# Moving the code of further turns behind the end of each engine's program

## The edit

The `If` goes. Behind each expert each engine still loads its two numbers and branches, but the branch now leads to a block that stands behind the end of that engine's program, and the next expert's code follows the branch directly. A block of a further turn loads the two numbers again, loops, and jumps back to the expert that follows. At the end of its program each engine jumps over all these blocks. The instructions inside a turn are the same, and so are SP's and GpSimd's programs.

```diff
-        @contextmanager
-        def further_turns(engine, e):
-
-            engine.wait_ge(sem["turns_listed"], 1)
+        branched_at = {}
+
+        def turns_of(engine, e):
             first = engine.value_load(TURNS[0:1, bass.ds(e, 1)], min_val=1, max_val=MAX_TURNS)
             end = engine.value_load(TURNS[0:1, bass.ds(e + 1, 1)], min_val=1, max_val=MAX_TURNS)
-            with engine.If(end > first):
-                with engine.Fori(first, end) as c:
-                    yield c
+            return first, end
+
+        def branch_if_further(engine, name, e):
+
+            engine.wait_ge(sem["turns_listed"], 1)
+            first, end = turns_of(engine, e)
+            branched_at[name, e] = nc.cur_bb
+            engine.br_cond(end > first, f"{name}_further{e}", f"{name}_next{e}")
+            nc.switch_body(f"{name}_next{e}", valid_engines=[engine.engine])
+
+        @contextmanager
+        def further_turns(engine, name, e):
+
+            nc.switch_body(f"{name}_further{e}", parent=branched_at[name, e], valid_engines=[engine.engine])
+            first, end = turns_of(engine, e)
+            with engine.Fori(first, end) as c:
+                yield c
+            engine.br(f"{name}_next{e}")
...
-                        with further_turns(pe, e) as c:
-                            pe.wait_ge(sem["ov_onehot"], c)
-                            transpose_weights(PWF)
...
+                        branch_if_further(pe, "pe", e)
             pe.wait_ge(sem["out_read"], NE + 1)
             combine(PWT[:, 1], OUTe, "y_ready", tell_each=True)
+
+            last_block = nc.cur_bb
+            pe.br("pe_finish")
+            for e in range(NE):
+                k, m = e % 2, 3 * (e % 4)
+                with further_turns(pe, "pe", e) as c:
+                    pe.wait_ge(sem["ov_onehot"], c)
+                    transpose_weights(PWF)
...
+            nc.switch_body("pe_finish", parent=last_block, valid_engines=[pe.engine])
```

More of the change, by code:

```diff
@@ L642, in _ @@
                                                  PS[:, 0, T * h:T * h + T], ACT.Copy).then_inc(sem["hidT_read"], 1)
[L643 to L650, removed]
+                        branch_if_further(act, "act", e)
             for a in range(TT):
@@ L656, in _ @@
                 nc.scalar.activation(rstd3[:, a:a + 1], ss3[:, a:a + 1], ACT.Sqrt).then_inc(sem["rms3_ready"], 1)
+            last_block = nc.cur_bb
+            act.br("act_finish")
+            for e in range(NE):
+                with further_turns(act, "act", e) as c:
+                    act.wait_ge(sem["ov_gather"], c)
+                    nc.scalar.activation(PWTF, PS[:, 0, 0:T], ACT.Copy)
+                    nc.scalar.activation(xeF, PS[:, 1:3, :].rearrange("p b (k t) -> p (b k) t", t=P)[:, :, 0:SLOTS], ACT.Copy).then_inc(sem["ov_copied"], 1)
+                    act.wait_ge(sem["ov_t1"], c)
+                    nc.scalar.activation(sg, t1, ACT.Sigmoid, scale=ALPHA).then_inc(sem["ov_sg"], 1)
+                    act.wait_ge(sem["ov_hidT"], c)
+                    nc.scalar.activation(hidT.rearrange("p q s -> p (q s)"), PS[:, 0, :], ACT.Copy).then_inc(sem["ov_hidTc"], 1)
+            nc.switch_body("act_finish", parent=last_block, valid_engines=[act.engine])
         @block.vector
@@ L994, in _ @@
                         gated_out(OUTe[64 * k:64 * k + 64, :]).then_inc(sem["out_read"], 1)
[L995 to L1015, removed]
+                        branch_if_further(dve, "dve", e)
             gy = GAB_t[:, 2048:4096].rearrange("p (a d) -> p a d", a=TT)
@@ L1028, in _ @@
                                        op0=ALU.mult, op1=ALU.mult).then_inc(sem["result_ready"], 1)
+            last_block = nc.cur_bb
+            dve.br("dve_finish")
+            for e in range(NE):
+                with further_turns(dve, "dve", e) as c:
+                    V.tensor_scalar(POS[:, :, bass.ds(e, 1)], POS[:, :, bass.ds(e, 1)], -float(SLOTS), None, ALU.add).then_inc(sem["ov_place"], 1)
+                    dve.wait_ge(sem["ov_place"], c)
+                    for a in range(TT):
+                        last = V.tensor_tensor(P1F[:, a, 0:SLOTS], iota64, POS[:, a, bass.ds(e, 1)].broadcast_to([P, SLOTS]), ALU.is_equal)
+                    last.then_inc(sem["ov_gathering"], 1)
+                    dve.wait_ge(sem["ov_gathering"], c)
+                    for a in range(TT):
+                        last = V.tensor_tensor(PWF[:, a, 0:SLOTS], P1F[:, a, 0:SLOTS], COMB[:, a, bass.ds(e, 1)].broadcast_to([P, SLOTS]), ALU.mult)
+                    last.then_inc(sem["ov_onehot"], 1)
+                    dve.wait_ge(sem["ov_gate"], c + 1)
+                    V.tensor_scalar(t1, PS[:, 0, :], LIMIT, None, ALU.min).then_inc(sem["ov_t1"], 1)
+                    dve.wait_ge(sem["ov_sg"], c)
+                    V.tensor_tensor(t1, t1, sg, ALU.mult)
+                    dve.wait_ge(sem["ov_up"], c + 1)
+                    V.tensor_scalar(u_sb.rearrange("p (h n) -> p h n", h=2), PS[:, 1:3, 0:T], LIMIT, -LIMIT, ALU.min, ALU.max).then_inc(sem["ov_uread"], 1)
+                    dve.wait_ge(sem["ov_uread"], c)
+                    V.scalar_tensor_tensor(out=hid, in0=u_sb, scalar=1.0, in1=t1, op0=ALU.add, op1=ALU.mult).then_inc(sem["ov_hid"], 1)
+                    dve.wait_ge(sem["ov_down"], c + 1)
+                    gated_out(OUTF[0:64, :]).then_inc(sem["ov_out"], 1)
+            nc.switch_body("dve_finish", parent=last_block, valid_engines=[dve.engine])
         @block.tensor
@@ L1474, in _ @@
             pe.wait_ge(sem["out_read"], NE + 1)
             combine(PWT[:, 1], OUTe, "y_ready", tell_each=True)
+            last_block = nc.cur_bb
+            pe.br("pe_finish")
+            for e in range(NE):
+                k, m = e % 2, 3 * (e % 4)
+                with further_turns(pe, "pe", e) as c:
+                    pe.wait_ge(sem["ov_onehot"], c)
+                    transpose_weights(PWF)
+                    gather(P1F, "ov_gather")
+                    pe.wait_ge(sem["ov_copied"], c)
+                    project("gate", m % 4, xeF, 0, 0, 512, "ov_gate", sel=k)
+                    project("up", (m + 1) % 4, xeF, 1, 0, T, None, sel=k)
+                    project("up", (m + 1) % 4, xeF, 2, T, T, "ov_up", sel=k)
+                    pe.wait_ge(sem["ov_hid"], c)
+                    transpose_hidden(0)
+                    transpose_hidden(1).then_inc(sem["ov_hidT"], 1)
+                    pe.wait_ge(sem["ov_hidTc"], c)
+                    pe.wait_ge(sem["out_read"], e + 2)
+                    down((m + 2) % 4, (0, 1, 2, 3), "ov_down")
+                    pe.wait_ge(sem["ov_out"], c)
+                    combine(PWTF, OUTF, "ov_comb")
```

## The computation

```
logits = h @ router_w + router_b
top_v, top_i = top_k(logits, 4);  comb = softmax weights at top_i, else 0     # (256, 32)
for e in range(32):
    gt  = minimum(h @ w_gate[e] + b_gate[e], 7)
    up  = clip(h @ w_up[e] + b_up[e], -7, 7)
    hid = (up + 1) * gt * sigmoid(1.702 * gt)
    y  += comb[:, e:e+1] * (hid @ w_down[e] + b_down[e])
x = rms_norm(x + gate2 * y)
```

## Where the time went without the edit

| what | value |
|---|---|
| median of three runs | 1464.71 us |
| profiled execution | 1459.56 us, span 1457.7 us |
| PE busy | 1297.5 us (89%), granted clock 0.962 in the mean |
| DVE, ACT, POOL busy | 355.0, 141.1, 69.8 us |
| DMA queue q1 (all weights) | 461.82 MB, 81.7% of 16 engines |
| chain that ended last | PE 87%, issue 7%, ACT 2%, DVE 2%, DMA 1% |

### Profiler output for the unedited kernel

The page is one execution under the profiler, slowest core; times in us unless marked ns, Lnnn a source line. Parts: engine busy times, 40 slices in busy tenths (PEclk is TensorE's granted clock), DMA queues, the critical chain, the costliest instruction groups (busy, mean ns, idle before and its releaser), DMA issues.

```text
span 1457.7 us, 17682 instructions
## 1 busy us (share of the span) xinstructions
PE 1297.5 (89%) x7687; PEld 751.8 (52%) x7687; DVE 355.0 (24%) x616; ACT 141.1 (10%) x241; POOL 69.8 (5%) x113
## 2 busy tenths in 40 slices
PE   5999999999997988879788988888897988898787
PEld 3887779787544444435434444344443443444343
DVE  2283254536711111111111111111111011111113
ACT  0241300000310000000000000000000000000001
POOL 6000120102200000000000000000000000000000
PEclk9999999999999999999999999999999999999999
DMA  9834531419579999999999999990999999999991
GB/s 343 274 116 136 210 119 61 168 62 374 193 306 389 404 408 408 398 402 380 409 397 397 396 408 406 408 409 38 382 409 408 375 408 375 408 408 407 405 385 50
DMA packets 130851, 467.94 MB, mean 321 GB/s; under 512 B 4198, under 2 KB 6048, under 8 KB 130724
## 3 DMA queue, kind: packets, MB, share of 16 engines
q1 hardware_dynamic: 129444, 461.82, 81.7%
q0 software_dynamic: 1280, 4.21, 0.9%
HBM read 464.96 MB, written 1.06 MB: 320 GB/s over the span
## 4 chain that ended last, share of the span: by engine, by line
PE 87%; issue 7%; ACT 2%; DVE 2%; DMA 1%; SPq 0%; POOL 0%; DVEq 0%
PE PS L1392 33%; PE PS L1408 16%; PE PS L1110 10%; PE PS L1368 6%; PE PS L1375 4%; PE PS L1246 3%; PE PS L1055 2%; PE PS L1315 2%; PE PS L1400 2%; PE PS L1236 1%; ACT GAB_t L634 1%; PE PS L1217 1%; PE PS L1394 1%; PE PS L1302 1%; PE PS L1107 1%
## 5 line engine op out<-in xcount | busy, mean ns | idle before, releaser
L1392 PE MATMUL PS<-ring,GAB_t 128*64 128x256 f32 (+1 forms) x3072 | 481.0, 463 | 58.6 <-issue 40.8
L1392 PEld LDWEIGHTS PS<-ring,GAB_t 128*64 128x64 f32 x3072 | 230.6, 139 | 287.8 <-issue 209.7
L1408 PE MATMUL PS<-ring,PR_t 128*64 128x512 f32 x1056 | 241.0, 598 | 18.8 <-ACT PR_t L641 18.1
L1408 PEld LDWEIGHTS PS<-ring,PR_t 128*64 128x64 f32 x1056 | 78.6, 137 | 138.5 <-issue 134.4
L1110 PE MATMUL PS<-hT_t,ring 128*128 128x256 f32 x608 | 136.1, 380 | 0.6 <-DVE hT_t L716 0.6
L1110 PEld LDWEIGHTS PS<-hT_t,ring 128*128 128x128 f32 x608 | 113.7, 190 | 16.4 <-issue 1.1
L979 DVE TENSOR_SCALAR PR_t<-PS 128x512 f32<-128x512 f32 x32 | 22.1, 692 | 398.6 <-PE PS L1394 398.6
L1368 PE MATMUL PS<-QK_t,hT_t 128*128 128x128 f32 x512 | 81.7, 334 | 6.9 <-issue 6.9
L1368 PEld LDWEIGHTS PS<-QK_t,hT_t 128*128 128x128 f32 x512 | 80.3, 250 | 7.7 <-issue 7.7
L985 DVE TENSOR_SCALAR PR_t<-PS 128x256 f32<-128x256 f32 x64 | 27.2, 425 | 210.5 <-PE PS L1394 210.5
L957 DVE TENSOR_TENSOR PR_t<-PS,GAB_t 64x512 f32<-64x512 f32 x32 | 21.9, 684 | 213.5 <-PE PS L1408 213.5
(11 more groups left out here) (312 smaller groups left out, 880.1 us busy)
## 6 DMA issues: line engine op xcount, KB each, us to landing
ring<-in_exp_w_down SPq DMA_DIRECT2D x64, 2048.0 KB, 14.4
ring<-in_exp_w_gate SPq DMA_DIRECT2D x32, 4096.0 KB, 19.5
ring<-in_exp_w_up SPq DMA_DIRECT2D x32, 4096.0 KB, 16.5
ring<-in_w_ada SPq DMA_DIRECT2D x12, 2048.0 KB, 8.2
ring<-in_w_in SPq DMA_DIRECT2D x10, 2048.0 KB, 12.3
ring<-in_w_out SPq DMA_DIRECT2D x2, 2048.0 KB, 11.6
ring<-in_w_branch_b SPq DMA_DIRECT2D x1, 2048.0 KB, 13.9
ring<-in_w_branch_a SPq DMA_DIRECT2D x1, 2048.0 KB, 7.8
```

What stands on the lines that cost most here:

```text
L1392: last = M.matmul(o, x[:, s, :], quarters(w[:, s, :])[:, js, h, :], start=(s == 0), stop=False, tile_position=(0, 64 * h))
L1408: last = M.matmul(PS[64 * h:64 * h + 64, 3, :], hidT[:, q, 64 * f:64 * f + 64], w[:, 4 * (q // 2) + 2 * f + q % 2, 512 * h:512 * h + 512], ...
```

## Forecast, written ahead of the run

PE bounds the kernel, with 84.4 us of instruction-fetch gaps; afterwards the weight loads do. Legs gain 27.8 and 24.1, jumps cost 4 and 2.5: 45.4 us off 1459.56 gives 1414.2, plus 5.15 for the median, 1419 us; range 1409 to 1438.

## Timing with the edit

Change in run time: -3.5%.

The median fell from 1463.86 us (1460.65 to 1466.01, four runs) to 1412.37 us (1411.05 to 1413.61, four runs): ratio 0.965, 95% interval 0.9628 to 0.9672. The profiled execution fell from 1459.56 to 1413.46 us, its span from 1457.7 to 1411.6.

What follows compares the result with a forecast made beforehand.

Steps and rivals of the forecast that it cites:

- rival (b): At expert borders: gaps are the price of register loads and branch as such, or something else there; 1471 us, chance 0.06.
- Leg A: Up to the end of expert 18's first turn: DMA decides, 977.6 instead of 1005.4, gain 27.8 us.
- the 3 us that I took off for the first loads: Start of leg A: first few loads still wait for free slots, an estimated loss of 3 us.
- Leg B with its jumps: From expert 18's first turn to the last down matmul: DMA decides, gain 24.1 us, less jumps of 4 and 2.5.
- The jump into the turn: At expert 18: far jump, with DVE's on the path, and numbers loaded again; cost 4 us, bounds 1.4 to 6.1.
- The jump back: PE's return to expert 19, which starts with a fetch: cost 2.5 us, bounds 0 to 4.7.
- The end of the program: Each program's final jump over the blocks, hidden behind SP's last store: cost 0, bounds 0 and 3 us.
- the median of the runs lies 5.15 above the profiled time: Last step of the sum: turns the forecast profiled time of 1414.2 us into the median, 1419.
- By PE alone: Each leg's end with only its gaps removed from PE's time: 954.0 for leg A, X + 405.5 for leg B.
- (d): Whole expert part: weights never catch up with PE, all 84.4 us come back less 6.5; 1387 us, chance 0.02.
- (a): At expert borders: only part of the gaps goes, as full DMA queues delay fetch; gain 36, 1429 us, chance 0.09.
- (c): Expert part: DMA is the bound already and the gaps are hidden; about 1463 to 1466 us, chance 0.05.

Runs made afterwards that it cites:

- experiment 3: Kernel before with only three quarters of each expert matrix loaded: 1452.05 us, ratio 0.9967.
- experiments 5 to 7: Kernel after with three quarters of each matrix loaded, plus a taken jump behind each expert over 1, 30 or 90 matmuls: 1336.51, 1335.98 and 1491.66 us.
- experiment 2: Kernel after, but PE's further turns in place as before; only ScalarE's and VectorE's behind the end: 1472.26 us, ratio 1.0093 to the kernel before.
- experiment 5: Kernel after with three quarters of each matrix loaded, plus a register load and taken jump over one matmul behind each expert: 1336.51 us.
- experiment 7: Kernel after with three quarters of each matrix loaded, plus a register load and taken jump over 90 matmuls behind each expert: 1491.66 us.
- experiment 11: Kernel after, unchanged, run once more beside the kernel with only PE's turns behind the end: 1412.93 us.
- experiment 4: Kernel after with only three quarters of each expert matrix loaded: 1336.18 us.
- experiment 8: Kernel after with three quarters of each matrix loaded; behind each expert PE jumps to a one-instruction stub behind its program's end and back: 1527.27 us.

## Looking back

### Why the prediction was right, and where it was not

**What bounds the kernel.** Right: experiment 3 shows that before did not wait for weights. The gaps are fetches behind a jump over code that has not come: the branch records stand for 4.6 us in the median before and for 0.07 us after, experiments 5 to 7 change nothing but the length of the skip, experiment 2 leaves the gaps in place, and rival (b), register loads or branch as such, falls with experiment 5. The Trainium skill, "Runtime: NRT & Kernel Launch", section "Instruction fetch mechanics", has the stall for a target outside the window; the trace agrees, with branch records of up to 6.6 us. Its 128 KiB for PE's store do not fit the 28 gaps of experiment 7: a skip there is some 22 KB of code by the 44 packets of 16 KB that 32 skips brought, an estimate, and would lie inside. The Trainium skill, "Advanced Engine Details and Errata", section "Control Flow Timing", prices a compare-and-branch at about 108 ns. The records of this case lie around that only where the code is there, 69 ns not taken and 219 ns for the short taken jump of experiment 5, and not for the long jumps, 4.6 us before and 5.3 us in experiment 7.

**Leg A**, forecast 27.8 us, was 32.0. The DMA was the one that counted, as said. 1.9 us lie ahead of the experts (the first gate begins at 408.7 instead of 410.5), and they are chance: the same gate begins at 405.9 in the trace of before with less to load and at 406.0 in that of experiment 11, which is the kernel after. The last load, the second half of expert 18's down matrix, is issued at 942.69 and lands 23.9 us later, at 966.6; the first is issued at 416.03 and lands at 428.8. So the 52 loads between took 537.8 us, not 535.6 + 3: of the 3 us that I took off for the first loads some 2 were lost. And expert 18 ends 6.8 us behind the last landing, not 8.1; the 33.4 us of the sum for an even expert were read from a stretch that begins behind a gap, with slower matmuls in it.

**Leg B with its jumps**, forecast 24.1 - 6.5 = 17.6 us, was 14.95. The jump into the turn cost 6.97 - 2.54 = 4.43 (forecast 4). The jump back cost nothing (forecast 2.5, within bounds of 0 to 4.7). What was missing: the turn itself ran slower behind its 7 us gap. From its first matmul to the release of the gate slot 12.35 us passed before (1020.26 - 1007.91) and 15.0 after (995.34 - 980.35); its gather took 6.16 us, where the same gather without a gap takes 3.74, and the window of the kernel after from 970 to 990 us has a granted clock of 0.74:

```profile
970.00:990.00 20.00, 12.07 (x60) 8.26 (x58) 2.27 (x7) 0.87 (x2) 0.00 (x0) 0.74 0.22 86
```

That is 2.6 us on the path. The rest, some 2 us, is within the loads: the last half matrix is issued at 1367.72 and lands at 1391.3, 383.0 us behind the first landing at 1008.3, where 37 x 10.3 = 381.1 were forecast.

**The end of the program**, forecast 0, cost 0.85 us in the tail.

The profiled executions thus differ by 46.1 us against a forecast of 45.4. That it comes so close is partly luck: the forecast of leg A was 4.2 us too small, that of leg B with its jumps 2.65 and that of the end 0.85 too large, and these mostly cancel. The predicted median, 1419, was 6.6 us too high, and that is the last step of the sum: "the median of the runs lies 5.15 above the profiled time". After, the median lies 1.1 under it. The 5 us were not an offset but lie within the spread of the kernel before, 1446 to 1473 us over all its runs here; the kernel after, which spreads over 4.3 us, hasn't got it.

**"By PE alone"** was mis-sized in both legs and in rival (d): 84.4 us less 4.4 expected in experiment 4, 123 measured, because the busy time behind a gap was taken as it stood in the trace. The row for it was there, a gate of 8.71 us. This step of the prediction was wrong, though it did not change the sum, since the DMA counted in both legs. What it changed is when the lead is gone: PE needs 517.84 - 463.26 = 54.6 us for a pair after (from the gate of expert 2 to that of expert 4), not 57.95, and so the waits for weights begin at expert 5 (554 us) and, in leg B, at expert 25 (1185 us), not at expert 8 and in the last four. The timeline of PE after has these rows:

```profile
463.26 3.23 PE L1416 MATMUL PS<-ring,GAB_t 128*64 128x512 f32 x14 [1.11 <-ACT GAB_t L648]
...
517.84 2.37 PE L1416 MATMUL PS<-ring,GAB_t 128*64 128x512 f32 x10 [1.11 <-ACT GAB_t L648]
...
554.33 1.95 PE L1416 MATMUL PS<-ring,GAB_t 128*64 128x256 f32 x16 [2.65 <-DMA ring<-in_exp_w_up]
...
1185.22 2.83 PE L1416 MATMUL PS<-ring,GAB_t 128*64 128x512 f32 x6 [3.83 <-DMA ring<-in_exp_w_gate]
```

**The rivals.** (a), a part of the gaps left, and (c), hidden gaps, fall with the waits after and with experiment 3. (d) is not this kernel, but it is what experiment 4 measures with smaller loads.

### What to carry to other kernels

When PE's idle time ends with nothing that the profile shows and stands behind a branch, ask how far the branch jumps: a skip of a third of a turn's code was free, one of the whole turn's length cost up to 5 us of idle time and half as much again in slower matmuls behind it. The record of the branch on the engine's sequencer shows it without any experiment: 3.3 to 7.5 us where the target had not come, 0.07 to 0.4 us otherwise. Move rare code behind the end only on the engine whose code is long, since each far jump is paid on the rare path by the engine that has the others waiting. And before adding up gaps, look for the next bound: here the lead of the loads, refilled by each long stop and used up after it, decided how much of 123 us came back.

### What the runs showed of the hardware

- A gap of about 4 us slows the matmuls behind it, at a granted clock of 0.50 in the first 2 us of work of the one looked at: gate 8.71 us behind 4.10 us of idle time, 8.78 behind 3.44, instead of 7.09; gather 6.16 us behind 6.97, instead of 3.74. In all 42.9 us of busy time for 84.4 us of gaps.
- A taken branch of PE stands for 0.2 to 0.4 us where its target is near (a skip of 1 or 30 matmuls), and for 3.3 to 7.5 us where its target has to be fetched.
- A far jump of PE and the jump back from it cost about 6.8 us together, all of it on the way out; code at the far place isn't kept until the next expert (experiment 8). The jump back from the longer block of a further turn took 0.2 us in the kernel after and 5.9 us in experiment 8.
- The gaps hardly depend on the load of the DMA queues: 82.9 us at a DMA share of 0.78, 84.4 at 0.99.
- Kernels with fetch gaps mostly spread from run to run: 26.6 us between the fastest and the slowest run of before, 16 in experiment 7, against 4.3 of after and about 1 in experiments 4 and 5. Experiment 8, with the longest gaps, spreads over 4.4 us only, so the gaps alone are not shown to be the cause. The profiled executions of before and of experiment 3 are 10.3 us apart; 8.4 of them are PE's busy time (1297.5 and 1289.1 us), 1.5 the gaps.
